# A two-layer encoder, one core: the SSD scan's decay masks split into two fp32r parts and made on GpSimd, with x·dt and the gating moved there too

**Profile.** One profiled execution on the slowest core, in us unless ns is written; L12 is line 12 of the kernel. 1 busy time (PEld: TensorE's weight loads), 2 busy tenths in 40 slices (PEclk: granted clock), 3 DMA queues, 4 the chain that ended last, 5 costly groups with the idle time before them and its releaser, 6 DMA issues. The chain is left out here.

```text
span 1856.3 us, 22093 instructions
## 1 busy us (share of the span) xinstructions
PE 1524.1 (82%) x7021; PEld 1142.8 (62%) x7021; DVE 1036.9 (56%) x1538; ACT 778.4 (42%) x1311; POOL 378.4 (20%) x424
## 2 busy tenths in 40 slices
PE   6997976797979859968499999973985499999980
PEld 5795646686868647844376766642663367676750
DVE  4642972646464652135477776737435577767744
ACT  4336841545454561033365555521102255555530
POOL 2000001121211100010243434321001234343420
PEclk9998987899989979989799999995997599999995
DMA  5100002000000022083499999938114389999946
GB/s 185 47 1 1 1 0 67 20 16 16 19 11 12 1 84 99 1 315 147 174 354 357 358 356 363 350 143 359 61 40 180 136 303 359 360 361 356 359 180 277
DMA packets 87612, 316.88 MB, mean 171 GB/s; under 512 B 23105, under 2 KB 41195, under 8 KB 60408
## 3 DMA queue, kind: packets, MB, share of 16 engines
q1 hardware_dynamic: 67097, 274.04, 38.9%
q0 software_dynamic: 19296, 33.60, 4.8%
q10 hardware_dynamic: 1152, 8.39, 1.1%
HBM read 298.13 MB, written 54.53 MB: 190 GB/s over the span
## 5 line engine op out<-in xcount | busy, mean ns | idle before, releaser
L88 DVE TENSOR_TENSOR w_lo_e<-w_raw,w_hi_e 128x2048 fp32r<-128x2048 f32 x128 | 292.8, 2296 | 129.1 <-ACT w_hi_e L1621 129.1
L1621 ACT ACTIVATE w_hi_e<-w_raw 128x2048 fp32r<-128x2048 f32 x128 | 244.4, 1918 | 81.1 <-DMA w_raw<-in_expert_w 54.9
L1584 PE MATMUL ps<-w,hiddenT_e 128*128 128x512 f32 x512 | 233.5, 599 | 9.6 <-DVE hiddenT_e L1669 9.6
L1603 PE MATMUL ps<-w_hi_e,xT_hi_e 128*128 128x512 f32 x512 | 206.7, 404 | 0.0
L1603 PE MATMUL ps<-w_lo_e,xT_hi_e 128*128 128x512 f32 x512 | 201.1, 393 | 0.0
L1603 PE MATMUL ps<-w_hi_e,xT_lo_e 128*128 128x512 f32 x512 | 201.0, 392 | 0.0
L1584 PEld LDWEIGHTS ps<-w,hiddenT_e 128*128 128x128 f32 x512 | 98.0, 192 | 108.8 <-issue 104.0
L1531 POOL DMA_INDIRECT y_rows<-y_block_e,scatter_rows_e x64 | 65.2, 1019 | 346.4 <-DVE y_block_e L1674 319.1
L88 DVE TENSOR_TENSOR xT_lo_e<-ps,xT_hi_e 128x512 fp32r<-128x512 f32 x132 | 85.1, 686 | 78.1 <-ACT xT_hi_e L1627 78.0
L1632 ACT ACTIVATE y_block_e<-ps 128x512 f32<-128x512 f32 x64 | 38.3, 598 | 195.5 <-PE ps L1584 195.5
L1526 POOL COPY scatter_rows_e<-slot_y 128x1 int32 (+1 forms) x64 | 110.7, 1729 | 7.2 <-issue 7.2
(11 more groups left out here) (320 smaller groups left out, 2963.3 us busy)
## 6 DMA issues: line engine op xcount, KB each, us to landing
w_raw<-in_expert_w SPq DMA_DIRECT2D x128, 1024.0 KB, 13.9
w<-in_expert_w SPq DMA_DIRECT2D x64, 1024.0 KB, 8.9
h_rows<-h_ffn SPq DMA_DIRECT2D x16, 512.0 KB, 15.3
y_by_token_mix<-y_rows SPq DMA_DIRECT2D x8, 1024.0 KB, 12.4
w_fourier_dft<-fourier_rows SPq DMA_DIRECT2D x4, 2048.0 KB, 23.8
y_by_token<-y_rows ACTq DMA_DIRECT2D x8, 1024.0 KB, 11.5
w_ssd_raw<-in_w_in SPq DMA_DIRECT2D x5, 1024.0 KB, 5.5
w_qkv_raw<-in_w_in SPq DMA_DIRECT2D x9, 512.0 KB, 3.9
```

What stands on the lines that cost most here:

```text
L88: return e.tensor_tensor(out=out, in0=a, in1=b, op=op)
L1584: last = nc.tensor.matmul(g.ps[:, 5 + half, :], hT[:, j, :], w2s[:, s, j, half * HALF:(half + 1) * HALF], start=j == 0, stop=j == 1)
L1603: last = nc.tensor.matmul(g.ps[:, s, :], a[:, s, j, :], b[:, s, :, j, :], start=j == 0 and n == 0, stop=j == KT - 1 and n == 2)
L1621: nc.scalar.activation(wh[:, s, n, :, :], raw[:, s, n, :, :], ACT.Copy).then_inc(whr, 1)
```

**Starting point.**

| what | before |
|---|---|
| time, median of 3 (lowest to highest) | 1858.15 us (1858.14 to 1859.94) |
| the profiled execution: its own time, its span | 1858.14 us, 1856.3 us |
| busy: PE, DVE, ACT, POOL | 1524.1, 1036.9, 778.4, 378.4 us |
| mean granted TensorE clock | 0.909 of full speed |
| SSD stage, stretch 181 to 256 us: PE busy | 74.0 of 75 us |
| the same stretch: DVE, ACT, POOL busy | 70.2, 57.4, 0.0 us |

**Reference program.**

```python
def segsum(a):
    t = a.shape[-1]
    rep = jnp.broadcast_to(a[..., :, None], a.shape + (t,))
    strict = jnp.tril(jnp.ones((t, t), dtype=bool), -1)
    rep = jnp.where(strict, rep, 0.0)
    ss = jnp.cumsum(rep, axis=-2)
    return jnp.where(jnp.tril(jnp.ones((t, t), dtype=bool)), ss, -jnp.inf)

def ssd_scan(xdt, dta, bh, ch):
    ...
    ac = dta.reshape(b, c, SSD_CHUNK, h).transpose(0, 3, 1, 2)
    a_cs = jnp.cumsum(ac, axis=-1)
    l_mat = jnp.exp(segsum(ac))
    y_diag = jnp.einsum('bclhn,bcshn,bhcls,bcshp->bclhp', cc, bc, l_mat, xc)
    decay_states = jnp.exp(a_cs[..., -1:] - a_cs)
    states = jnp.einsum('bclhn,bhcl,bclhp->bchpn', bc, decay_states, xc)
    ...
    y_off = jnp.einsum('bclhn,bchpn,bhcl->bclhp', cc, states, jnp.exp(a_cs))
    return (y_diag + y_off).reshape(b, s, h, p)

def ssd_mixer(z, xbc, dt_raw, conv_w, conv_b, dt_bias, a_log, d_skip, norm_w):
    ...
    y_f = ssd_scan(xs * dt_f[..., None], dt_f * a[0], bh, ch)
    flip = lambda t: jnp.flip(t, axis=1)
    y_b = flip(ssd_scan(flip(xs * dt_b[..., None]), flip(dt_b * a[1]), flip(bh), flip(ch)))
    y = y_f + y_b + d_skip.astype(f32)[:, None] * xs
    y = y.reshape(b, s, SSD_WIDTH) * jax.nn.silu(z.astype(f32))
    return rmsnorm(y, norm_w)
```

**Modification.**

`a_masked` is no longer one float32 tile of two step buffers but two parts in fp32r: dt·a is rounded to fp32r (`dta_hi`) and the rest kept as a second part, and each part is multiplied with the mask. Its second dimension, formerly the step's buffer, now is the part, so one step's masks are held at a time. GpSimd makes them, in four instructions of 128x1024 a step in place of ScalarE's 16 of 128x128. The strict masks are copied once to fp32r, and `segsums` has eight fp32r matmuls a step in place of four float32 ones. GpSimd also makes `x_dt`, now single-buffered, and does the gating, in the order in which chunks are finished, two at a time behind steps 6 and 7 and four after the last.

```diff
--- before.py
+++ after.py
@@ -569,10 +569,13 @@
         r1, r2 = sb("dt_pos", [P, NC, 16]), sb("dt_abs", [P, NC, 16])
         ex = sb("decays", [P, 384])
         half_mask = lambda gr: g.masks[:, 5 * P + gr:5 * P + gr + 1]
-        am = sb("a_masked", [P, 2, 2, SSD_H, P])
+        am = ctx.enter_context(nc.sbuf_tensor("a_masked", [P, 2, 2, SSD_H, P], F32R))
+        ahl = sb("dta_parts", [P, 2, NC, 16])
+        a_hi = ctx.enter_context(nc.sbuf_tensor("dta_hi", [P, NC, 16], F32R))
+        masks_r = ctx.enter_context(nc.sbuf_tensor("masks_r", [P, 2, P], F32R))
         lm = sb("l_mat", [P, 2, 2, SSD_H, P])
         cb = sb("cb_masked", [P, 2, 2, P])
-        xd = sb("x_dt", [P, 2, 2, SSD_W])
+        xd = sb("x_dt", [P, 2, SSD_W])
         xw = sb("x_decayed", [P, 2, SSD_W])
         st = sb("state", [P, 2, SSD_W])
         off = sb("y_off", [P, SSD_W])
@@ -581,7 +584,7 @@
         ss, rs = sb("ssd_sumsq", [P, NC]), sb("ssd_rstd", [P, NC])
         dtm = [g.sem(f"softplus_{n}") for n in ("in", "exp", "ln")]
         ar, cum, exr, wdr = g.sem("dta_ready"), g.sem("cumsums_ready"), g.sem("decays_ready"), g.sem("state_weights_ready")
-        vs = g.sem("dve_ssd_step")
+        vs, apr, mkr = g.sem("dve_ssd_step"), g.sem("dta_parts_ready"), g.sem("masks_r_ready")
         amr, seg, lr, mr = g.sem("a_masked_ready"), g.sem("segsum_ready"), g.sem("l_exp_ready"), g.sem("m_ready")
         cbr, yd, ydr = g.sem("cb_ready"), g.sem("y_diag_ready"), g.sem("y_diag_added")
         xdr, xwr, inc, inr = g.sem("x_dt_ready"), g.sem("x_decayed_ready"), g.sem("state_inc_ready"), g.sem("state_updated")
@@ -600,7 +603,6 @@
                 nc.scalar.activation(r2[:], r2[:], ACT.Exp, scale=-1.0).then_inc(dtm[1], 1)
                 act.wait_ge(dtm[1], 1)
                 nc.scalar.activation(r2[:], r2[:], ACT.Ln, bias=1.0).then_inc(dtm[2], 1)
-                act.wait_ge(ar, 1)
                 act.wait_ge(cum, 1)
                 nc.scalar.activation(ex[:], g.ps[:, 7, 0:384], ACT.Exp).then_inc(exr, 1)
                 e4 = ex[:, 0:256].rearrange("p (q c h) -> p q c h", q=4, h=SSD_H)
@@ -615,23 +617,11 @@
                             last = nc.scalar.activation(xw[:, d, cols], xs[:, c, cols], ACT.Copy, scale=e4[:, 2 + d, c, h:h + 1])
                         last.then_inc(xwr, 1)
 
-                def masked(i):
-
-                    wait(act, seg, i - 1)
-                    for d in range(2):
-                        for h in range(SSD_H):
-                            last = nc.scalar.activation(am[:, i % 2, d, h, :], mask((M_LE, M_GE)[d]), ACT.Copy, scale=a[:, i, 8 * d + h:8 * d + h + 1])
-                    last.then_inc(amr, 1)
-
-                masked(0)
-                masked(1)
                 act.wait_ge(wdr, 2)
                 decayed(0)
                 for i in range(NC):
                     if 0 < i < NC - 1:
                         decayed(i)
-                    if 0 < i < NC - 1:
-                        masked(i + 1)
                     act.wait_ge(seg, i + 1)
                     wait(act, yd, i - 1)
                     nc.scalar.activation(lm[:, i % 2, 0].rearrange("p h n -> p (h n)"), g.ps[:, 0:2, :].rearrange("p a n -> p (a n)"),
@@ -653,12 +643,12 @@
                 nc.tensor.matmul(g.ps[:, 7, 256:384], mask(M_ONE), a[:].rearrange("p c n -> p (c n)"), start=True, stop=True).then_inc(cum, 1)
 
                 def segsums(i):
-                    pe.wait_ge(amr, i + 1)
+                    pe.wait_ge(amr, 4 * i + 4)
                     wait(pe, lr, i)
                     for half in range(2):
-                        for d in range(2):
-                            last = nc.tensor.matmul(g.ps[:, half, :], mask((M_GT, M_LT)[d]),
-                                                    am[:, i % 2, d].rearrange("p h n -> p (h n)")[:, half * HALF:(half + 1) * HALF], start=d == 0, stop=d == 1)
+                        for n, (d, part) in enumerate(((0, 0), (0, 1), (1, 0), (1, 1))):
+                            last = nc.tensor.matmul(g.ps[:, half, :], masks_r[:, d, :],
+                                                    am[:, part, d].rearrange("p h n -> p (h n)")[:, half * HALF:(half + 1) * HALF], start=n == 0, stop=n == 3)
                     last.then_inc(seg, 1)
 
                 def cb_products(i):
@@ -671,6 +661,7 @@
                             pe.wait_ge(cbr, 2 * i + 1)
 
                 cb_products(0)
+                pe.wait_ge(mkr, 1)
                 segsums(0)
                 for i in range(NC):
                     if i + 1 < NC:
@@ -696,12 +687,41 @@
                     wait(pe, ydr, i)
                     for h in range(SSD_H):
                         for d in range(2):
-                            last = nc.tensor.matmul(g.ps[:, 5, h * 64:h * 64 + 64], lm[:, i % 2, d, h, :], xd[:, i % 2, d, h * 64:h * 64 + 64],
+                            last = nc.tensor.matmul(g.ps[:, 5, h * 64:h * 64 + 64], lm[:, i % 2, d, h, :], xd[:, d, h * 64:h * 64 + 64],
                                                     start=d == 0, stop=d == 1)
                     last.then_inc(yd, 1)
 
             @block.gpsimd
             def _(pool):
+                pool.wait_ge(apr, 2)
+
+                def masked(i):
+                    wait(pool, seg, i)
+                    for part in range(2):
+                        for d in range(2):
+                            tt(nc.gpsimd, am[:, part, d], mask((M_LE, M_GE)[d]).unsqueeze(1).to_broadcast([P, SSD_H, P]),
+                               ahl[:, part, i, 8 * d:8 * d + 8].unsqueeze(2).to_broadcast([P, SSD_H, P]), ALU.mult).then_inc(amr, 1)
+
+                def gated(n):
+
+                    c = done_order[n]
+                    pool.wait_ge(ydr, c + 1)
+                    pool.wait_ge(yor, max(2 * c - 1 if c > 0 else 0, 2 * (NC - 1 - c) if c < NC - 1 else 0))
+                    tt(nc.gpsimd, y[:, c, :], y[:, c, :], mixed[:, c, SSD_W:], ALU.mult).then_inc(yg, 1)
+
+                masked(0)
+                masked(1)
+                for i in range(NC):
+                    for d in range(2):
+                        wait(pool, yd, i)
+                        tt(nc.gpsimd, hv(xd[:, d, :]), hv(xs[:, i, 0:SSD_W]), bh(dt[:, i, 8 * d:8 * d + 8]), ALU.mult).then_inc(xdr, 1)
+                    if i + 2 < NC:
+                        masked(i + 2)
+                    if i > NC // 2 + 1:
+                        for n in range(2):
+                            gated(2 * (i - NC // 2 - 2) + n)
+                for n in range(2 * (NC // 2 - 2), NC):
+                    gated(n)
                 pool.wait_ge(sq, NC)
                 nc.gpsimd.tensor_scalar(rs[:], ss[:], 1.0 / SSD_W, EPS, ALU.mult, ALU.add).then_inc(fin, 1)
                 pool.wait_ge(fin, 1)
@@ -722,6 +742,13 @@
                 tt(V, a[:], dt[:], b3(g.dtb[:, 16:32]), ALU.mult).then_inc(ar, 1)
 
                 dve.wait_ge(ar, 1)
+                step(V.tensor_copy(a_hi[:], a[:]))
+                V.tensor_copy(ahl[:, 0], a_hi[:].bitcast(F32)).then_inc(apr, 1)
+                tt(V, ahl[:, 1], a[:], a_hi[:].bitcast(F32), ALU.subtract).then_inc(apr, 1)
+                for d in range(2):
+                    ins = V.tensor_copy(masks_r[:, d, :], mask((M_GT, M_LT)[d]))
+                ins.then_inc(mkr, 1)
+
                 def start_sum(c):
                     return tt(V, hv(y[:, c, :]), hv(xs[:, c, 0:SSD_W]), bh(g.dskip[:]), ALU.mult)
 
@@ -737,20 +764,8 @@
                     tt(V, y[:, i, :], y[:, i, :], g.ps[:, 5, :], ALU.add).then_inc(ydr, 1)
                     dve.wait_ge(ydr, i + 1)
 
-                def x_dt(i):
-
-                    for d in range(2):
-                        tt(V, hv(xd[:, i % 2, d, :]), hv(xs[:, i, 0:SSD_W]), bh(dt[:, i, 8 * d:8 * d + 8]), ALU.mult).then_inc(xdr, 1)
-
-                def gated(c):
-
-                    dve.wait_ge(ydr, c + 1)
-                    dve.wait_ge(yor, max(2 * c - 1 if c > 0 else 0, 2 * (NC - 1 - c) if c < NC - 1 else 0))
-                    tt(V, y[:, c, :], y[:, c, :], mixed[:, c, SSD_W:], ALU.mult).then_inc(yg, 1)
-
                 start_sum(0)
                 step(start_sum(NC - 1))
-                x_dt(0)
                 e4 = ex[:, 0:256].rearrange("p (q c h) -> p q c h", q=4, h=SSD_H)
                 e5 = ex[:, 256:384].rearrange("p (c q) -> p c q", q=16)
                 dve.wait_ge(exr, 1)
@@ -794,16 +809,10 @@
                             ins.then_inc(inr, 1)
                     if i + 1 < NC:
                         mask_cb(i + 1)
-                        x_dt(i + 1)
-                    if i > NC // 2:
-                        gated(i - 1)
-                        gated(NC - i)
                     if i < NC // 2 - 1:
                         start_sum(i + 1)
                         step(start_sum(NC - 2 - i))
                 add_diagonal(NC - 1)
-                gated(NC - 1)
-                gated(0)
                 dve.wait_ge(fin, 2)
                 for c in range(1, NC, 2):
```

**Forecast.** TensorE and VectorE were taken to bound the SSD stage; with GpSimd's 11.9 us filling the old period it would end within 2 us of before, and about a quarter of 48 us contention, 12 us, gave 1870 us, range 1853 to 1900.

**Outcome.** Run time went up by 1.2%.

The changed kernel took 1881.7 us (median of 4 runs, 1880.1 to 1886.4), beside 1859.05 us for the kernel before: a ratio of 1.0122, 95% interval 1.0100 to 1.0146, so 22.7 us slower. The profiled execution of the changed kernel took 1890.6 us, the longest of its runs; that of the kernel before took 1858.1. So differences between the two traces (32.5 us between the spans) are larger than the timed 22.7 us.

A forecast was written before the change was run, and what follows sets the result against it.

The forecast's parts named there:

- What bounds the stage: SSD stage, about 115 us: TensorE and VectorE both bound it, step period 11.87 us; GpSimd does nothing.
- TensorE saves 1.5 us a step: SSD mask matmuls: four fp32 ones cost 3.4 us a step, eight fp32r ones 1.9, so 1.5 us off.
- GpSimd needs 11.9 us a step: SSD stage: GpSimd's four 128x1024 products (9.5 us) and two of 512 (2.4) fill the old period; stage ends within 2 us.
- The price of sharing: SSD stage: VectorE products with two SBUF inputs contend with GpSimd; about a quarter of full exclusion taken, 12 us.
- The bound of 48 us for full exclusion: SSD stage: some 10 VectorE products a step, 0.69 us each, excluded by GpSimd: 6.9 us a step, 48 over seven.
- The way to the other side: SSD stage: no interference, masks a tenth cheaper than the subtraction row, TensorE's saving shows: period 11 us, 1851 us; faster 0.13.
- the subtraction: GpSimd's one earlier subtraction of 128x1024, 2.38 us, taken as the time of each mask product.

**Why the prediction had the direction right and the size wrong.**

The prediction said 1870 us, 12 slower than the kernel before; measured was 22.7 us slower. The main cause is lock-out. While GpSimd makes the decay masks, each VectorE product with two inputs in SBUF waits until GpSimd's running instruction is all but over: 128x512 products that took 0.69 us took 1.0 to 1.5 us on average by group and up to 2.4, and the two of 128x64 took 1.86 on average instead of 0.22. With GpSimd kept about as busy by powers of 12 elements in place of masks the kernel took 1868.3 us instead of 1881.7, and VectorE's `l_mat` products averaged 0.76 us.

The runs split the 22.7 us in four terms, each the difference of two neighbouring ratios to the kernel before, times 1859 us, in the order in which the parts were put on. The ratios' intervals are 0.27% to 0.46% wide, so each term may be off by some 3 to 5 us:

| what is added | ratio | us |
|---|---|---|
| fp32r mask products, with the first chunk's masks reused for all chunks | 0.9956 | -8.2 |
| x_dt and gating on GpSimd | 0.9988 | +5.9 |
| GpSimd's time for the masks (powers in their place) | 1.0049 | +11.3 |
| what the masks read and write in SBUF | 1.0122 | +13.6 |

Step by step:

- **What bounds the stage** (TensorE and VectorE together, GpSimd free) held. VectorE was busy for 70.2 and TensorE for 74.0 of 75 us before.
- **TensorE saves 1.5 us a step** by eight fp32r matmuls in place of four float32 ones. Right in kind: eight steps would be 12 us, and with the masks nearly free and nothing else moved the kernel gained 8.2 us; there VectorE, at 0.69 us a product, was busy for 73.0 of 75 us and TensorE for 68.7, so VectorE was the limit.
- **GpSimd needs 11.9 us a step, the old period, so the stage ends within 2 us of before.** This sum failed, and it is the larger miss: without the masks' traffic, with powers in their place, the kernel was 9.1 us slower (1868.3 us), and the profiled stage took 127.0 us instead of 120.7. The sum's durations were not far off for this: a mask instruction was put at 2.38 us and took 1.89 alone and 2.34 where a product of VectorE slipped in; one of 128x512, put at 1.19, took 1.04 and 1.49. GpSimd's round under the powers was 12.3 us beside the predicted 11.9. What the sum left out is the start and the hand-over. The kernel before had two mask buffers, so its second group of mask matmuls began 9.5 us after the first; with one buffer it began 12.8 us after (powers) and 12.7 (masks). From the first group to the last it took 90.5 us with the powers and 105.1 with the masks, 79.7 before. In the changed kernel, the steps between these groups last 11 to 13 and 17 to 21 us in turn: where VectorE is late, TensorE is too, and GpSimd stands still before the full buffer, 27.9 us in all; TensorE waits 10.5 us for GpSimd.
- **The price of sharing, "about a quarter" of full exclusion, 12 us.** The amount is near the 13.6 us that the change from powers to masks made timed (23.0 us between the two profiled stages, where the changed kernel's profiled execution was its longest), but that is luck: no row stood behind the quarter, and the mechanism was another. Nothing was shared; each product waited for nearly a whole instruction. The bound of 48 us for full exclusion was right as a count of VectorE's time: its slowed groups hold 49.7 us more, of which 15.5 were given back by the products that left VectorE. The 13.6 us are not all of the lock-out's price either. With x_dt and the gating alone on GpSimd beside nearly free masks, VectorE's `l_mat` products averaged 931 ns instead of 687, so part of the 5.9 us is lock-out too; the powers, 2.26 us each, stand for masks that without VectorE's products in between take 1.89, so part of the 11.3 us may be as well. How much wasn't separated.
- **The way to the other side,** no interference and a shorter GpSimd period, did not come, since there was interference. Its other half was better than supposed: masks alone took 1.89 us, a fifth under the 2.38 us of the subtraction, so a round without interference would be 9.6 us (an estimate: four of 1.89, two of 1.04). No run shows what the kernel would take then.

The Trainium skill (SBUF — State Buffer, Who interferes with whom) says that a VectorE instruction with two SBUF inputs contends with a GpSimd instruction that reads SBUF, and (SBUF: two separate sides) that the shared port pair is an exclusive lock for the whole instruction, not a split of bandwidth. By that rule every such product waits for a mask instruction's end; the trace agrees for the masks, with products that end half a microsecond behind GpSimd's boundaries; it does not for the powers of 12 elements, 2.26 us long, under which the products took 0.69 us. The prediction had cited contention but put a fraction on it.

Cutting each mask instruction into four tells lock from bandwidth once more: VectorE's `l_mat` products fell from 1531 to 954 ns with the same bytes moved. It was no remedy, at 1895.6 us, because GpSimd's own total rose from 70.1 to 97.9 us and TensorE waited 40.3 us for it. And with x_dt and the gating given back to VectorE and the masks still on GpSimd, the kernel took 1886.3 us: GpSimd had some 30 us less to do, and nothing was won.

One thing stays open: x_dt and gating on GpSimd cost 5.9 us where the masks are nearly free, and moved alone they made the kernel before slower by 7.1 us (1865.1 us), but the profiled stages differ by 1.7 and 4.5 us only. Some of the rest may lie in attention, which was 3.7 us longer in the first of these pairs and whose length varied between 312 and 317 us from one profiled execution to the next, and some in the few us by which each timed difference may be off.

**What to carry to other kernels.**

Before elementwise work goes to an idle GpSimd, count the instructions of VectorE in the same stretch that have two inputs in SBUF: each can wait for nearly one whole GpSimd instruction that keeps moving data in SBUF, so what they cost VectorE is their number times the time that is left of it, not a share of bandwidth. Rows of earlier overlaps say nothing on it unless the VectorE side there had two SBUF inputs. And where a new engine's work just equals the old period, look at the buffer by which it hands over, at the first step above all: with one buffer and GpSimd full, the stage took 127 us instead of 121 even with the masks' lock-out gone.

**What the runs showed of the hardware beyond what was expected.**

Small instructions wait as well: 128x64 products of VectorE took 1.86 us on average under GpSimd's masks, 0.22 alone. GpSimd loses too, 0.45 us for each VectorE product that slips in (1889 to 2338 ns for 128x1024; 1.04 to 1.49 us for 128x512); the powers, at 2.25 us, also took up to 2.74. Yet GpSimd's powers of 12 elements, 2.26 us in the median and reading and writing SBUF, held nobody up: `l_mat` products under them took 692 ns in the median. What locks is thus not the instruction's length alone. The powers differ from the masks in operation as well as in elements, so whether the lock ends with the reading, and whether reads or writes hold it, wasn't separated.
